# Another order in the prologue of a two-block transformer kernel: inputs ahead of modulation weights, copies on another engine, projection rows between modulation tiles

## What was changed

In front of all weight units, SyncE issues the eight loads of X and CX; before, they stood between the first units. The norm's matmul moves from behind the third modulation tile to behind the first. ScalarE instead of VectorE copies the modulation rows of the first layer. VectorE adds all squares first, and then handles two modulation columns, two modulated blocks and their low parts at a time. TensorE's list has rows 0 to 5 of the first projection pair between the modulation tiles 4 to 7 and their transposes; before, all eight rows stood behind the last one. PSUM slots of these tiles are given by hand, and the two weight units of the rows are loaded between the modulation units instead of behind them; ScalarE rounds them, and the next one, at three fixed places.

```diff
--- before.py
+++ after.py
@@ -84,8 +84,7 @@
 ADA += [(0, j) for j in range(8, 12)] + [(1, j) for j in range(12)]
 ADA_BESIDE = {(i // 2, 3 + i % 2): i + 8 for i in range(16)}
 HIGH_AT = [1, 3, 4, 6, 7, 9, 10]
-SS_AFTER = 2
-INPUTS_AT = {1: 0, 2: 1, 3: 2, 4: 3}
+EARLY = 8
 GLA_FIRST = [("gv", 0), ("gv", 1), ("gv", 2), ("gv", 3)]
 GLA_FILL = [[[("gv", 4)], [("gv", 5)], [("gg", 0)], [("gg", 1)], ["next"], [("gg", 2)], [("gg", 3)]]]
 GLA_FILL += 2 * [[[("gv", 0), ("gv", 1), "ss"], [("gv", 2), ("gv", 3)], [("gv", 4), ("gv", 5)], [("gg", 0)], [("gg", 1)],
@@ -107,13 +106,23 @@
 
 
 
+    @staticmethod
+    def arow_sem(i):
+        return ("arow_first", i + 1) if i < EARLY else ("arow", i + 1 - EARLY)
+
     def __init__(self):
         self.index, self.free, self.first, self.count = {}, [], [], []
         self.split, self.units, self.ada = [], [], 0
         self.last = {}
         self.slot, self.before, self.in_slot, self.turn = [], [], {}, 0
 
-        def tile(key, free, weights=(), again=None, slots=None, beside=None):
+        def ahead_of_use(weights):
+            for w in weights:
+                if len(self.split) % UT == 0:
+                    self.units.append(("split", len(self.split) // UT))
+                self.split.append(w)
+
+        def tile(key, free, weights=(), again=None, slots=None, beside=None, loaded=None):
             self.index[key] = n = len(self.free)
             self.free.append(free)
             if beside is None:
@@ -128,12 +137,11 @@
             start = len(self.split)
             if again is not None:
                 start, weights_n = self.first[self.index[again]], self.count[self.index[again]]
+            elif loaded is not None:
+                start, weights_n = loaded
             else:
                 weights_n = len(weights)
-                for w in weights:
-                    if len(self.split) % UT == 0:
-                        self.units.append(("split", len(self.split) // UT))
-                    self.split.append(w)
+                ahead_of_use(weights)
             self.first.append(start)
             self.count.append(weights_n)
             for i in range(start, start + weights_n):
@@ -144,7 +152,7 @@
                 self.units.append(("raw", self.ada))
                 self.last[("raw", self.ada)] = len(self.free)
                 self.ada += 1
-            tile(("ada", i), [("arow", i + 1)], slots=slots)
+            tile(("ada", i), [self.arow_sem(i)], slots=slots)
 
         def ada_t(i, slots=None, beside=None, also=()):
             tile(("adaT", i), [("mod", i + 1), *also], slots=slots, beside=beside)
@@ -156,15 +164,23 @@
             tile(("ss", name), [("n_rs", 2 * NI[name] + 1)])
 
 
-        for i in range(8):
-            ada(i)
-            if i:
-                ada_t(i - 1)
-            if i == SS_AFTER:
-                norm("n0")
-        ada_t(7)
-        tile(("c", 0), [("craw", 1)])
-        tile(("c", 1), [("craw", 2)], [("win0", k, m) for k in range(KD) for m in range(2)])
+        first_rows = [("win0", k, m) for k in range(KD) for m in range(2)]
+        ada(0, [2])
+        tile(("ss", "n0"), [("n_rs", 1)], slots=[0])
+        ada(1, [3])
+        for i in range(2, 4):
+            ada_t(i - 2, [2])
+            ada(i, [3])
+        ada_t(2, [2])
+        ada_t(3, [3])
+        ahead_of_use(first_rows[:UT])
+        for i in range(4, 8):
+            ada(i, [2])
+            ada_t(i, [3])
+            if i == 5:
+                ahead_of_use(first_rows[UT:])
+        tile(("c", 0), [("craw", 1)], slots=[0])
+        tile(("c", 1), [("craw", 2)], slots=[1], loaded=(0, len(first_rows)))
         for m in range(2, 5):
             tile(("c", m), [("craw", m + 1)], ktiles("win0", m))
         for m in range(8):
@@ -507,12 +523,11 @@
 
         @block.sync
         def _(sy):
-            ns = {}
+            for i in range(KD // 2):
+                two = slice(2 * i, 2 * i + 2)
+                sy.dma_start(X[:, two, :], a["xT"][:, two, :]).then_inc(sem(f"in{i}"), 16)
+                sy.dma_start(CX[:, two, :], a["ctxT"][:, two, :]).then_inc(sem(f"in{i}"), 16)
             for c, (kind, i) in enumerate(plan.units):
-                if c in INPUTS_AT:
-                    two = slice(2 * INPUTS_AT[c], 2 * INPUTS_AT[c] + 2)
-                    sy.dma_start(X[:, two, :], a["xT"][:, two, :]).then_inc(sem(f"in{INPUTS_AT[c]}"), 16)
-                    sy.dma_start(CX[:, two, :], a["ctxT"][:, two, :]).then_inc(sem(f"in{INPUTS_AT[c]}"), 16)
                 if c >= RAW:
 
                     was, j = plan.units[c - RAW]
@@ -613,37 +628,43 @@
             def ada_t(i, at=0):
 
                 ps = tile(("adaT", i))
-                pe.wait_ge(sem("arow"), i + 1)
+                name, count = plan.arow_sem(i)
+                pe.wait_ge(sem(name), count)
                 for m in range(2):
                     last = nc.tensor.matmul(ps[:, at + 2 * m:at + 2 * m + 2], arow(i)[:, m * P:(m + 1) * P], sel[:, :],
                                             start=True, stop=True)
                 done(last)
 
             BOTH, XO = [(0, T), (T, N)], [(0, T)]
+            def first_row(k):
+
+                pe.wait_ge(sem("lo"), SAT["n0"] + 1 + k)
+                for m in range(2):
+                    ps = opened(("c", m), k == 0)
+                    w = tuple(weights(("c", 1), 2 * k + m))
+                    for c0, c1 in BOTH:
+                        last = product(ps[:, c0:c1], w, (Hhi[:, k, c0:c1], Hlo[:, k, c0:c1]), k == 0, k == KD - 1)
+                    if k == KD - 1:
+                        done(last, ("c", m))
+
             pe.wait_ge(sem("cnd"), 1)
-            for i in range(8):
+            ada(0)
+            pe.wait_ge(sem("consts"), 16 * 3)
+            pe.wait_ge(sem("ones"), 2)
+            norm("n0")
+            ada(1)
+            for i in range(2, 4):
+                ada_t(i - 2)
                 ada(i)
-                if i == 0:
-                    pe.wait_ge(sem("consts"), 16 * 3)
-                    pe.wait_ge(sem("ones"), 2)
-                else:
-                    ada_t(i - 1)
-                if i == SS_AFTER:
-                    norm("n0")
-            ada_t(7)
-            def by_rows(keys, cols, hi, lo, ready):
-
-                out = [tile(key) for key in keys]
-                for k in range(KD):
-                    pe.wait_ge(sem("lo"), ready + k)
-                    for n, (ps, cs) in enumerate(zip(out, cols, strict=True)):
-                        w = tuple(weights(keys[-1], len(keys) * k + n))
-                        for c0, c1 in cs:
-                            last = product(ps[:, c0:c1], w, (hi[:, k, c0:c1], lo[:, k, c0:c1]), k == 0, k == KD - 1)
-                        if k == KD - 1:
-                            done(last)
-
-            by_rows([("c", 0), ("c", 1)], [BOTH, BOTH], Hhi, Hlo, SAT["n0"] + 1)
+            ada_t(2)
+            ada_t(3)
+            for i, rows in zip(range(4, 8), [(0, 1), (2, 3), (4, 5), (6, 7)], strict=True):
+                ada(i)
+                if i < 7:
+                    first_row(rows[0])
+                ada_t(i)
+                for k in rows[i < 7:]:
+                    first_row(k)
             for m in range(2, 5):
                 tile(("c", m))
                 done(linear(("c", m), Hhi, Hlo, 0, None, BOTH))
@@ -1163,11 +1184,30 @@
 
             squares("n0", both, lambda k: [(f"in{k // 2}", 32)])
             ac.wait_ge(sem("consts"), 48)
-            root("n0", False)
-            for k in range(KD):
-                shifted(0, (k, Hhi))
-                if k in (3, 4, 5):
-                    convert(plan.index[("adaT", 7)], 1)
+            def modulation_row(i):
+                ps = psum(("ada", i), False)
+                act(arow(i), ps[:, 0:2 * P], ACT.Copy, sem_name="arow_first")
+
+            modulation_row(0)
+            root("n0", False, False)
+            modulation_row(1)
+            modulation_row(2)
+            shifted(0, (0, Hhi))
+            modulation_row(3)
+            shifted(0, (1, Hhi))
+            convert(plan.index[("adaT", 3)], 1, NU)
+            modulation_row(4)
+            shifted(0, (2, Hhi))
+            shifted(0, (3, Hhi))
+            modulation_row(5)
+            convert(plan.index[("adaT", 5)], 1, NU)
+            modulation_row(6)
+            shifted(0, (4, Hhi))
+            shifted(0, (5, Hhi))
+            modulation_row(7)
+            convert(plan.index[("adaT", 7)], 1, NU)
+            shifted(0, (6, Hhi))
+            shifted(0, (7, Hhi))
             for m in range(5):
                 ps = psum(("c", m))
                 act(craw[:, m, :], ps[:, 0:N], ACT.Copy, sem_name="craw")
@@ -1727,21 +1767,15 @@
             do(nc.vector.memset(ones[:, :], 1.0), "ones")
             do(nc.vector.memset(small2[:, :], 0.0), "ones")
             ve.wait_ge(sem("vec"), 16)
-            ada(0)
-            sums("n0", [1, 2, 3])
-            ada(1)
-            sums("n0", [4, 5])
```

(18 more changed lines are left out.)

## The computation

```python
def modulation(cond, w, bias):
    m = jax.nn.silu(cond) @ w + bias
    return jnp.split(m, 3, axis=-1)

def rms_norm(x, g, eps=EPS):
    xf = x.astype(F32)
    y = xf * lax.rsqrt(jnp.mean(xf * xf, axis=-1, keepdims=True) + eps)
    return (y * g.astype(F32)).astype(x.dtype)

# in first_block, layer i
sx, scx, gx = (m[:, None, :] for m in modulation(c, ada_w[i], ada_b[i]))
sc, scc, gc = modulation(c_ctx, ada_w[i], ada_b[i])
hx = rms_norm(x, norm_g[i]) * (1 + scx) + sx
hc = rms_norm(ctx, norm_g[i]) * (1 + scc) + sc
# in mla_mixer, for h = hx and hc
cq, ckv, kr, gate = split_last(h @ w_in, (MLA_Q_RANK, MLA_KV_RANK, MLA_ROPE, MLA_WIDTH))
...
```

## Baseline

| what | value |
| --- | --- |
| median of 3 runs | 1996.94 us (1990.29 to 1999.94) |
| span of the profiled execution | 1994.6 us (its own time is not recorded apart from this) |
| mean granted TensorE clock over the span | 0.983 |
| busy over the span: TensorE, VectorE, ScalarE, GpSimd | 95%, 54%, 45%, 33% |
| TensorE busy in 0 to 10, 10 to 20, 20 to 30 us | 1.08, 4.19, 9.18 us |
| TensorE busy in 30 to 40, 40 to 50, 50 to 60 us | 6.84, 6.52, 10.00 us |
| granted clock in 30 to 40, 40 to 50, 50 to 60 us | 0.74, 0.58, 1.00 |
| bytes moved in 0 to 10, 10 to 20, 20 to 30, 30 to 40 us | 241, 417, 295, 345 GB/s |
| raw unit, from issue to landing | 3.4 to 11.7 us in the first 60 us |

### One profiled run, no edit

How to read it: one execution, slowest core, us unless ns; L and a number is a source line. 1 busy time by engine, 2 the same in 40 slices (tenths; PEclk the granted TensorE clock), 3 DMA queues, 4 the chain that set the end, 5 groups by cost and what they waited for, 6 DMA issues and landing times.

```text
span 1994.6 us, 29273 instructions
## 1 busy us (share of the span) xinstructions
PE 1904.1 (95%) x11647; PEld 1572.4 (79%) x11647; DVE 1078.8 (54%) x1511; ACT 894.8 (45%) x1239; POOL 660.5 (33%) x286
## 2 busy tenths in 40 slices
PE   5999999998989999989899999999999999999997
PEld 4888888886877888778657888888888788888886
DVE  5223777775267656858985551354535655513544
ACT  4444777776246445463334441344322344423432
POOL 1323232234211111143314444443444434444433
PEclk8999999998999999999999999999999999999999
DMA  8221112123111111132202323223323223232321
GB/s 304 69 69 48 57 57 104 54 74 140 53 60 54 45 53 54 54 105 65 84 22 85 106 88 103 95 95 96 95 95 95 85 84 106 87 104 95 95 96 53
DMA packets 48823, 168.71 MB, mean 85 GB/s; under 512 B 5552, under 2 KB 7856, under 8 KB 48688
## 3 DMA queue, kind: packets, MB, share of 16 engines
q1 hardware_dynamic: 46384, 162.03, 24.8%
q10 hardware_dynamic: 2304, 4.81, 0.7%
HBM read 164.72 MB, written 2.10 MB: 84 GB/s over the span
## 4 chain that ended last, share of the span: by engine, by line
PE 59%; DVE 8%; ACT 2%; issue 1%; DMA 0%; POOL 0%; ACTq 0%; DVEq 0%
PE ps L575 19%; PE ps L576 18%; PE ps L577 18%; DVE wS L2162 1%; DVE X L1640 1%; DVE wS L1634 1%; ACT sq L1112 1%; PE ps L892 1%; DVE tab_tmp L1634 1%; PE ps L825 0%; DVE sp L1634 0%; DVE tmp L1634 0%; DVE acc L1634 0%; DVE tmp L1640 0%; DVE hf L1634 0%
## 5 line engine op out<-in xcount | busy, mean ns | idle before, releaser
L1618 POOL TENSOR_TENSOR wlo<-raw,whi 128x1024 fp32r<-128x1024 f32 x241 | 586.5, 2446 | 1096.5 <-ACT whi L1094 1096.5
L1094 ACT ACTIVATE whi<-raw 128x1024 fp32r<-128x1024 f32 x251 | 258.5, 1056 | 506.0 <-PE ps L577 495.6
L575 PE MATMUL ps<-Ahi,whi 128*128 128x512 f32 (+1 forms) x784 | 309.4, 395 | 12.4 <-POOL wlo L1618 5.2
L577 PE MATMUL ps<-Ahi,wlo 128*128 128x512 f32 (+1 forms) x784 | 305.6, 390 | 0.0
L576 PE MATMUL ps<-Alo,whi 128*128 128x512 f32 (+1 forms) x784 | 304.3, 388 | 0.0
L575 PEld LDWEIGHTS ps<-Ahi,whi 128*128 128x128 f32 x784 | 148.5, 189 | 47.2 <-issue 7.1
L1634 DVE TENSOR_TENSOR ps<-ps,rstd 128x1024 f32<-128x1024 f32 (+1 forms) x60 | 69.7, 1161 | 210.4 <-PE ps L577 179.2
L576 PEld LDWEIGHTS ps<-Alo,whi 128*128 128x128 f32 x784 | 148.4, 189 | 31.7 <-issue 0.5
L577 PEld LDWEIGHTS ps<-Ahi,wlo 128*128 128x128 f32 x784 | 148.3, 189 | 31.8
L1640 DVE SCALAR_TENSOR_TENSOR cv<-ps,vec,cv 128x511 f32<-128x511 f32 (+1 forms) x176 | 131.9, 749 | 70.6 <-ACT cv L1112 66.0
L575 PE MATMUL ps<-Fhi,whi 128*128 128x512 f32 (+1 forms) x427 | 166.5, 390 | 2.8 <-DVE Flo L1634 2.8
(11 more groups left out here) (296 smaller groups left out, 3884.7 us busy)
## 6 DMA issues: line engine op xcount, KB each, us to landing
raw<-in_units SPq DMA_DIRECT2D x299, 512.0 KB, 3.6
X<-in_xT SPq DMA_DIRECT2D x4, 512.0 KB, 9.6
X<-in_xT ACTq DMA_DIRECT2D x4, 512.0 KB, 5.1
out_xT<-X SPq DMA_DIRECT2D x8, 256.0 KB, 2.3
CX<-in_ctxT SPq DMA_DIRECT2D x4, 256.0 KB, 9.7
acc<-in_rope ACTq DMA_DIRECT2D x1, 384.0 KB, 3.1
gmw<-in_gmw ACTq DMA_DIRECT2D x1, 384.0 KB, 3.5
bs<-in_bs ACTq DMA_DIRECT2D x1, 384.0 KB, 4.2
```

Source lines behind the costliest of these rows:

```text
L575: nc.tensor.matmul(out, sh, mh, start=first, stop=False)
L577: return nc.tensor.matmul(out, sl, mh, start=False, stop=last)
L1094: nc.scalar.activation(whi[:, s % CONV, :], raw[:, c % RAW, :], ACT.Copy).then_inc(sem("whi"), 1)
L1618: nc.gpsimd.tensor_tensor(wlo[:, s % CONV, :], raw[:, plan.unit_at[("split", s)] % RAW, :], whi[:, s % CONV, :].bitcast(fp32), ALU.subtrac ...
```

## Forecast, written ahead of the run

TensorE was taken to wait for weight loads, the norm and VectorE's operands until the first pair ends, then to be the limit. Pair end at 64 to 69 us against 63.7, say 2 lost, gave 1999 us, range 1989 to 2009.

## Timing with the edit

Run time stayed within half a per cent, up by 0.49%.

The changed kernel takes 2006.52 us (median of 20 runs, 1996.79 to 2016.6) against 1997.01 us (20 runs, 1989.06 to 2007.6): ratio 1.0049, 95% interval [1.0035, 1.0063]. It is slower by some 10 us (7 to 13). The traced execution of the changed kernel is the fastest of its 20 (1996.79 us), so its end says nothing of the loss.

A forecast was written before the change was run, and what follows sets the result against it.

The forecast's parts named there:

- X first: Head of the chain: X's last pair loaded 5.3 us earlier, first modulated half at 25.7 instead of 28.44 us, gaining 2.7.
- ScalarE's copies: Modulation rows copied by ScalarE instead of VectorE: this takes away the 3.48 us wait for a row copy.
- The rows become links of the chain: First projection pair: rows at 2.1 us each, between modulation tiles and modulated pairs, end it at 64 us without GpSimd stalls.
- Three GpSimd conversions: VectorE operations in the chain, each met by a GpSimd conversion, take 2.44 us instead of 0.48; pair ends at 69 us.
- Of 0 to 5 us lost, take 2: End of the first projection pair: 64 to 69 us against 63.7, so 0 to 5 us lost, taken as 2.
- the half clock: Strongest way to end clearly slower: scattered rows on TensorE take about 2.1 us more for each of eight, 17 us, 2014 us.
- What moves the end of the pair moves the end almost one for one: After the first projection pair, about 63.7 us in, TensorE is the limit at 8.26 us per tile of eight weight blocks.

## Review

### Why the prediction was right in kind and too small in size

A row here is the work of one of the eight blocks of the modulated input on the first two projection tiles; a modulation tile gives, over its transpose, a column of shift or scale that VectorE needs for such blocks. The main cause, as the runs showed it: on TensorE's ordered list, rows 4 and 5 stood ahead of the last modulation tile. Row 4 waited 3.17 us for the low part of its block, then ran slowly, and the tile behind row 5, whose data were there, began at 55.19 us. The last modulation column reached VectorE at 57.61 instead of 49.13 us, 8.5 us late; from there to the eviction of the second projection tile it took 13.28 instead of 14.58 us, and the difference, 7.2 us, is the delay of the prologue. With these two rows alone put behind the last tile, that tile ran at 46.91 us, the eviction came at 61.65 us instead of 70.89 (63.71 before the change), and the whole ran at 0.9992 [0.9971, 1.0012] of the time before, against 1.0049 [1.0035, 1.0063] for the change as made. All the other parts of the change were still in that kernel.

The forecast was 1999 us, no measurable change, in a range of 1989 to 2009. The change was measurable, and for the worse. That 2006.52 us lies in the range, and the ratio 0.0001 inside the half per cent called no change, is owed to the width of the range and to luck; the sum missed the loss of the prologue.

The steps of the prediction, one by one:

- *X first gains 5.3 us in loading and 2.7 us at the first modulated block.* Close: block 6 of X was squared 4.6 us sooner (14.58 instead of 19.15), and the first modulated half started 3.1 us sooner (25.34 instead of 28.44). With the loads alone put back between the weight units, the eviction came 4.4 us later still, at 75.31 us (one trace), so this part of the change is a real gain inside a net loss.
- *ScalarE's copies take away a wait of 3.48 us for a row copy.* That wait went, but others took its place. ScalarE works in order too: its copy of the seventh modulation row (45.96 us) stood ahead of the shift of block 4. VectorE had that block ready at 45.40 us, and the shift began only at 46.37. The last transpose waited 0.65 us for ScalarE's copy.
- *The rows become links of the chain, and the pair then ends at 64 us without the meetings with GpSimd.* This is the mechanism that happened, down to the low part of the first weights (33.7 us forecast, 33.3 measured). The 64 us are not what the listed terms add up to. Seven rows at 2.1 us, two modulation tiles at 1.1 us (from the trace) and two pairs of modulated blocks at 4 us make 58.6 with the 33.7 before them; the transposes and copies between them, 2.7 us in the changed kernel's trace, bring it to 61.3. So 2.7 us of the forecast's 64 have no term. Against that the first of the two pairs was put too low: from its last column to row 4 it took 6.3 us (42.77 to 49.06) and not 4.
- *Three GpSimd conversions fall into the chain and add up to 5 us.* (At the forecast's own price, 2.44 - 0.48 us each, it would be 5.9.) All three met VectorE: 1.80, 1.13 and 2.83 us for operations of 0.16, 0.16 and 0.75 us, 4.7 us in all. But only the third was on the path. With the third conversion moved away, the way from the last column to the eviction shortened by 2.1 us; the first two hit scales whose blocks or shifts had slack, as the trace reads: row 2, behind the first, started without a wait, and the shift behind the second waited for the row copy anyway. No run moved these two.
- *Of 0 to 5 us lost, take 2; the half clock is only the extreme case, 17 us.* This is the step that failed: every row was priced at the full clock, 2.1 us, with nothing for the restarts behind waits. The prologue lost 7.2 us and the whole time some 10, so the forecast of 1999 us was 7.5 us short of 2006.52. The half clock is neither nothing nor all rows: in these traces part of the rows that come behind a wait run at it. A row at full clock takes 2.08 us. The kernel before has one such restart, its row 0, which took 3.6 us (45.29 to 48.89); the changed kernel has three. Row 0 took 2.9 us (33.41 to 36.29), row 4 3.5 us (49.06 to 52.59), rows 6 and 7 together 6.6 us (64.08 to 70.63): 0.8, 1.4 and 2.4 us too long, 4.6 in all. With the terms as the trace has them, the sum comes out: 61.3 us, restarts 4.6, the first pair 2.3 more than 4, the second 2.5 more (2.1 of it the third meeting with GpSimd) make 70.7; measured was 70.9.
- *What moves the end of the pair moves the end almost one for one.* Consistent, not shown to the end: 7.2 us at the eviction against 7 to 13 us in the medians. In the traces the delay is still 7.2 us at 188 us (a write of `V`, at 195.66 instead of 188.48). It is 3.6 us at the first write of `Fhi` (1095.8 instead of 1092.2) and 0.7 at the last (1929.0 instead of 1928.3). What took off the first 3.6 us was not looked for. The 2.9 after that go between 1447 and 1597 us, where TensorE ran at the slower of two paces in the trace of before (the last section has them): 430 matmuls from 1460 to 1560 us against 438 in the changed kernel. Whether the part of the loss above 7.2 us is chance is not settled.

On the stalls the Trainium skill, page "SBUF — State Buffer", section "SBUF: two separate sides", says that GpSimd and a VectorE operation with two inputs in SBUF share a port pair which one of them holds for its whole instruction, while the other waits. The trace agrees: a scale of 128x4 numbers, started 0.63 us after a GpSimd conversion of 2.42 us, took 1.80 us and ended with it, while the two additions ahead of it, with one input in PSUM, took their usual 0.16 us each inside the same conversion.

On the clock the trace shows that TensorE stood 6.58 us before row 6, that the granted clock of 60 to 70 us was 0.55, the lower level (1.2 GHz) for most of the stretch, and that it was 1.00 again from 70 us on. The Trainium skill, page "TensorE: Matmul & The Clock Gate", section "HAM oscillation — how this bites in real kernels", advises, for a thin matmul kernel that waits for its transfers, to do all K tiles of one M tile before the wait, so that TensorE stays warm. The waits here are for low parts, but the trace agrees in kind: with rows 4 to 7 done together behind the last tile, from 51.35 to 61.39 us, TensorE restarted once where the change restarts twice, and the four rows took 1.7 us more than at full clock instead of 3.8.

### What to carry to other kernels

Filling an engine's idle time with work from further down its list is free only if that work's operands are ready when its turn comes: rows 0 to 3 were, and were worth their place (without them amid the tiles the pair ended 5.7 us later); rows 4 and 5 were not, and held up the very tile that feeds the rows behind them. Before moving an item forward, look up when its last operand lands and what stands behind it on the same list. And price each new wait on TensorE with its slow restart (0.8 to 2.4 us here), not only with its idle time.

### What the runs showed of the hardware that was not expected

TensorE has two paces in long dense stretches, both at a granted clock of 1.00. Windows of TensorE alone (busy us, matmuls, clock, DMA share, GB/s), first the kernel before, then the changed kernel with rows 4 and 5 moved behind the last modulation tile:

```profile
1100.00:1200.00 100.00, 100.00 (x439) 1.00 0.30 99
1640.00:1740.00 100.00, 100.00 (x438) 1.00 0.30 95
```

```profile
1100.00:1200.00 100.00, 100.00 (x430) 1.00 0.29 95
1640.00:1740.00 100.00, 100.00 (x438) 1.00 0.29 95
```

The same instructions run at 439 or 430 matmuls in 100 us, 2% apart; from one matmul of 512 columns to the next it is 0.229 or 0.233 us. One trace has the slow pace in the first of these stretches, the trace with all rows behind the last modulation tile in the second (430), and the one with the loads put back in both (430 and 429); the other three have it in neither, though the kernel before has it between the two, from about 1450 to 1560 us. From the first to the last write of `Fhi`, 1928.3 - 1092.2 = 836.1 us in the kernel before, it is 833.2 us in the changed kernel and 845.8 us with the loads put back, though these programs don't differ there. The 12.6 us between the last two are a good part of the 18 to 20 us by which runs of one kernel spread; as no kernel was traced twice, that the pace makes this spread is not shown. What sets the pace wasn't tried.
